# Order of filler tiles in a two-block hybrid kernel: modulation tiles packed before the ends of their stretches, three first projection tiles begun, state-space tiles alternated

### What does this kernel compute?

```python
def first_block(x, c, w_ada, ...):
    c_act = jax.nn.silu(c)
    mod = (c_act @ w_ada[l] + b_ada[l])[:, None, :]            # six modulation vectors of 1024
    shift1, scale1, gate1, shift2, scale2, gate2 = jnp.split(mod, 6, axis=-1)
    h = rms_norm(x, norm1_w[l]) * (1.0 + scale1) + shift1
    x = x + gate1 * hybrid_mixer(h, ...)                       # 4 gated-delta-rule heads, short convolution, w_out
    h = rms_norm(x, norm2_w[l]) * (1.0 + scale2) + shift2
    x = x + gate2 * swiglu(h, w_gate[l], w_up[l], w_down[l])
    return rms_norm(x, norm_f_w)

def _hybrid_layer(x, pre_g, w_in, ...):
    h = _rmsnorm(x, pre_g)
    proj = jnp.einsum('bld,de->ble', h, w_in)
    z_ssm, xbc, dt_raw, q, k, v, f_raw, z_att, g_ssm, g_att = jnp.split(proj, _offsets(IN_SPLITS), axis=-1)
    xbc = jax.nn.silu(_causal_dwconv(xbc, conv_w, conv_b))     # a causal convolution of four taps
    ...
    y = _ssd_chunked(xs, dt, a, b_ssm, c_ssm, d_skip)          # four groups
    ...                                                        # times silu(z_ssm), normalised by group
    o = _forgetting_attention(heads(q), heads(k), heads(v), log_f)
    merged = jax.nn.sigmoid(g_ssm) * p_ssm + jax.nn.sigmoid(g_att) * p_att
    return x + _rmsnorm(jnp.einsum('bld,de->ble', merged, w_out), post_g)
```

### What does the change do?

Five things are moved; no product, tile or copy is added or dropped. (1) `spaced` gives each modulation vector its own share of the dense tiles and keeps the last two tiles of a share free of modulation tiles. (2) Three tiles of the first output projection, not two, are begun (six of their eight quanta) in the filler of the second head pair. (3) Of the eight tiles of the last such vector, three now stand before the sums of the second norm, three between sums and spread, two behind the spread; it was four and four. (4) The tiles behind the first state-space group's own use banks 6, 4, 0, 1, not 6, 0, 1, 7, the next tile begins on bank 7, and the first turn of `xs` into bank 4 waits for the second `z2` tile. (5) In the filler of state-space groups 0 to 2 the convolved `xbc` tiles take turns with the others, one by one.

```diff
--- before.py
+++ after.py
@@ -314,24 +314,30 @@
                 out += [t] + a[n * len(a) // len(ts):(n + 1) * len(a) // len(ts)]
             return out

+        def spaced(ts, *vectors):
+
+            share = [ts[n * len(ts) // len(vectors):(n + 1) * len(ts) // len(vectors)] for n in range(len(vectors))]
+            return [t for part_, a in zip(share, vectors) for t in mixed(part_[:-2], a) + part_[-2:]]
+
         self.weave([2, ("ab_scan",), 26, ("ab_turn",), 4],
                    self.dense([t._replace(bank=b) for t, b in zip(qkv(1) + others(0)[:1], (4, 5, 0, 1))]))
         self.turn = 2
-        self.weave(gdn_steps(0), self.dense(mixed(by_bank(others(0)[1:] + others(1) + qkv(2) + qkv(3)), ada(0) + ada(1))))
-        fill = self.dense(mixed(by_bank(others(2) + others(3)), ada(2)))
+        self.weave(gdn_steps(0), self.dense(spaced(by_bank(others(0)[1:] + others(1) + qkv(2) + qkv(3)), ada(0), ada(1))))
+        fill = self.dense(spaced(by_bank(others(2) + others(3)), ada(2)))
         out1 = by_bank([tile("wout1", mt, mov="b") for mt in range(KD)])
-        two = [self.dense([t]) for t in out1[:2]]
-        self.weave(gdn_steps(1), fill + two[0][:6] + two[1][:6])
-        self.run(two[0][6:] + two[1][6:])
-        self.run(self.dense(out1[2:]))
+        three = [self.dense([t]) for t in out1[:3]]
+        self.weave(gdn_steps(1), fill + [q for t in three for q in t[:6]])
+        self.run([q for t in three for q in t[6:]])
+        self.run(self.dense(out1[3:]))
         late = self.dense(ada(3))
         turned = late[-1][-2:]
         late[-1] = late[-1][:-2]
         self.add(("gain", 2))
-        self.run(late[:4])
+        self.run(late[:3])
         self.add(("norm_sum", "n2"))
-        self.run(late[4:])
+        self.run(late[3:6])
         self.add(("norm_spread", "n2"))
+        self.run(late[6:])
         self.normed("n2")
         mlp = [tile(kind, i, bank=2 * (i % 2) + b) for i in range(KF) for b, kind in enumerate(("gate", "up"))]
         self.run(self.together(mlp[:4]))
@@ -368,11 +374,16 @@
         for n, steps in enumerate(q):
             self.add(*steps, *after.get(n, ()))
         rest = z2(0) + gs(0)
-        self.weave([16, ("dt_turn",), 16], self.dense([t._replace(bank=b) for t, b in zip(rest, (6, 0, 1, 7))]))
-        self.turn = 0
+        self.weave([16, ("dt_turn",), 16], self.dense([t._replace(bank=b) for t, b in zip(rest, (6, 4, 0, 1))]))
+        self.turn = 2
         gates = [tile("ga", mt) for mt in range(KD)]
         own = [[gates.pop(0) for _ in range(n)] for n in EARLY_GATES]
-        for g, ts in enumerate((xbc(1) + own[0] + gs(1), z2(1) + own[1] + xbc(2), z2(2) + own[2] + xbc(3))):
+
+        def in_step(*lists):
+
+            return [t for ts in zip(*lists) for t in ts]
+
+        for g, ts in enumerate((in_step(xbc(1), own[0] + gs(1)), in_step(z2(1) + own[1], xbc(2)), in_step(z2(2) + own[2], xbc(3)))):
             self.weave(ssm_steps(g), in_turn(ts))
         last = in_turn(z2(3) + gs(2, 3))
         branch = self.banked([tile("wbs", mt, mov="b") for mt in range(KD)], (0, 1))
@@ -824,7 +835,7 @@
                 pe.wait_ge("a_ready", nth["rest", "plain", k])
             elif t.kind == "z2" and t.i == 0 and t.j == 0:
                 pe.wait_ge("a_ready", nth["rest", "np", k])
-            elif t.kind == "wout1" and t.i < 2:
+            elif t.kind == "wout1" and t.i < 3:
                 if k < HG:
                     pe.wait_ge("gdn_out", k + 1)
                 else:
@@ -1091,6 +1102,8 @@
                 ins = turn(bank[3][:, cc(t)], BT[:, cc(t)], ident[:])
             ins.then_inc(ev("b_turned"), 1)
             pe.wait_ge("s_skip", 2 * g)
+            if g == 0:
+                pe.wait_ge("z2_silu", 2)
             for u in range(2):
                 for t in range(2):
                     for j in range(2):
```

### Where does the old version spend its time?

One profiled execution on the slowest core, in us unless ns is written; L12 is line 12 of the kernel. 1 busy time (PEld: TensorE's weight loads), 2 busy tenths in 40 slices (PEclk: granted clock), 3 DMA queues, 4 the chain that ended last, 5 costly groups with the idle time before them and its releaser, 6 DMA issues.

```text
span 1440.2 us, 17887 instructions
## 1 busy us (share of the span) xinstructions
PE 1379.2 (96%) x7291; PEld 1114.6 (77%) x7291; DVE 724.3 (50%) x1346; ACT 578.7 (40%) x886; POOL 66.8 (5%) x88
## 2 busy tenths in 40 slices
PE   5999998998999999999999889999999999999998
PEld 4687786786878888888888768888887777777787
DVE  2757443733544333333345773776654555555552
ACT  3642324232333232222233545465424556556431
POOL 3003001300000000000001000000000000000000
PEclk9999999998999999999999999999999999999999
DMA  9343334231613333333333323333234233232411
GB/s 356 87 123 98 103 103 132 76 94 42 222 51 106 100 103 88 102 90 99 94 90 94 96 76 117 95 118 111 73 103 132 84 90 90 74 88 84 144 66 44
DMA packets 215948, 148.99 MB, mean 103 GB/s; under 512 B 8101, under 2 KB 202898, under 8 KB 215354
## 3 DMA queue, kind: packets, MB, share of 16 engines
q1 hardware_dynamic: 210544, 133.48, 31.6%
q10 hardware_dynamic: 5322, 14.36, 2.8%
HBM read 144.07 MB, written 3.75 MB: 103 GB/s over the span
## 4 chain that ended last, share of the span: by engine, by line
PE 85%; DVE 8%; ACT 5%; issue 1%; ACTq 1%; DMA 0%; POOL 0%; DVEq 0%
PE bank L854 23%; PE bank L856 22%; PE bank L855 22%; PE bank L1147 2%; PE bank L1167 2%; PE bank L892 2%; DVE w_lo L1699 1%; PE bank L1006 1%; PE bank L1019 1%; PE bank L1156 1%; ACT w_hi L1258 1%; DVE s_st L1766 1%; PE bank L1193 1%; PE bank L1191 1%; PE bank L1192 1%
## 5 line engine op out<-in xcount | busy, mean ns | idle before, releaser
L1699 DVE TENSOR_TENSOR w_lo<-raw,w_hi 128x1024 fp32r<-128x1024 f32 (+2 forms) x194 | 236.2, 1220 | 359.8 <-ACT w_hi L1258 358.7
L854 PE MATMUL bank<-a_hi,w_hi 128*128 128x512 f32 (+2 forms) x752 | 304.9, 405 | 6.8 <-DVE a_lo L1689 3.1
L855 PE MATMUL bank<-a_lo,w_hi 128*128 128x512 f32 (+2 forms) x752 | 297.0, 395 | 0.0
L856 PE MATMUL bank<-a_hi,w_lo 128*128 128x512 f32 (+2 forms) x752 | 297.0, 395 | 0.0
L854 PE MATMUL bank<-b_hi,w_hi 128*128 128x512 f32 x608 | 246.5, 405 | 13.8 <-DVE s_st L1766 10.3
L856 PE MATMUL bank<-b_hi,w_lo 128*128 128x512 f32 x608 | 239.7, 394 | 0.0
L855 PE MATMUL bank<-b_lo,w_hi 128*128 128x512 f32 x608 | 239.6, 394 | 0.0
L1258 ACT ACTIVATE w_hi<-raw 128x1024 fp32r<-128x1024 f32 (+2 forms) x194 | 200.2, 1035 | 83.0 <-PE bank L856 73.3
L854 PEld LDWEIGHTS bank<-a_hi,w_hi 128*128 128x128 f32 (+2 forms) x752 | 142.4, 189 | 43.3 <-issue 12.1
L856 PEld LDWEIGHTS bank<-a_hi,w_lo 128*128 128x128 f32 (+2 forms) x752 | 142.2, 189 | 32.3 <-issue 0.3
L855 PEld LDWEIGHTS bank<-a_lo,w_hi 128*128 128x128 f32 (+2 forms) x752 | 142.4, 189 | 28.6 <-issue 0.5
(11 more groups left out here) (366 smaller groups left out, 1675.0 us busy)
## 6 DMA issues: line engine op xcount, KB each, us to landing
raw<-in_w_in SPq DMA_DIRECT2D x100, 512.0 KB, 3.7
raw<-in_w_ada SPq DMA_DIRECT2D x24, 512.0 KB, 4.0
raw<-in_w_gate SPq DMA_DIRECT2D x22, 512.0 KB, 3.7
raw<-in_w_up SPq DMA_DIRECT2D x22, 512.0 KB, 3.7
early<-in_w_ada SPq DMA_DIRECT2D x16, 512.0 KB, 11.2
raw<-in_w_down SPq DMA_DIRECT2D x16, 448.0 KB, 3.5
raw<-in_w_out SPq DMA_DIRECT2D x8, 512.0 KB, 4.0
late<-in_w_ada SPq DMA_DIRECT2D x8, 512.0 KB, 8.2
```

The costliest lines, as they stand in the source:

```text
L854: mm(o, hi_k, x_hi, start=t.start and first_k, stop=False)
L855: mm(o, hi_k, x_lo, start=False, stop=False)
L856: last = mm(o, lo_k, x_hi, start=False, stop=t.stop and last_k)
L1699: tt(w_lo[s][:, 0:size], raw[s][:, 0:size], w_hi[q][:, 0:size].bitcast(F32), ALU.subtract).then_inc(ev("w_split"), 1)
```

### How fast was the old version?

| what | value |
|---|---|
| median of 3 runs | 1435.22 us (1435.08 to 1437.21) |
| the profiled execution, its span | 1441.42 us, 1440.2 us |
| TensorE busy (PE) | 1379.2 us, 96% |
| VectorE, ScalarE, GpSimd busy | 724.3, 578.7, 66.8 us |
| mean granted TensorE clock | 0.982 of full speed |
| one dense matmul, 128x128 by 128x512 (L854 to L856), mean | 0.389 to 0.405 us |
| rounding of a weight tile on ScalarE (L1258), mean | 1.035 us |
| remainder of a weight tile on VectorE (L1699), mean | 1.220 us |
| chain of waits that ended last | PE 85%, DVE 8%, ACT 5%, issue 1% |

### What did the forecast say?

TensorE is busy in 1379 of 1440 us, so only its waits and the slow clock behind them can shrink; 6 + 0.8 + 1 = 8 us off 1435.2 gave 1427.5 us, range 1419 to 1436, faster 0.74.

### Faster or slower?

Slower: a run takes 0.72% more time than it did.

| | before | changed |
|---|---|---|
| median | 1437.21 us (1434.77 to 1443.77, 7 runs) | 1450.71 us (1445.94 to 1452.64, 7 runs) |
| ratio to before, 95% interval | 1 | 1.0072, 1.0053 to 1.0091 |
| profiled execution, its span | 1441.42 us, 1440.2 us | 1448.57 us, 1447.3 us |

What follows compares the result with a forecast made beforehand.

Steps and rivals of the forecast that it cites:

- The alternation of tiles: State-space fillers, taken as alternation elsewhere: no wait to remove, so no term in the sum.
- the parts that were to gain 8 us: Packed modulation tiles 6 us, wait before gate and up 0.8 us, clock at the state-space start 1 us.
- the one that the prediction had named for group 0: Group 0: 6.19 us wait for the first tile's last tap, behind the mixing; the fourth tile still needs that bank.
- The packing of the modulation tiles: First block: three waits (2.93, 6.20, 2.15 us) go with two dense tiles behind each vector; net about 6 us gained.
- 2 us of slow clock: Modulation tiles: half clock behind the longest wait goes, estimated at 2 us from the 0.83 granted there.
- late splits: Packed filler: ring of six raw slots reaches fewer tiles ahead; four splits directly behind the tile before cost 2 us.
- The term for the seam: Between head pairs: next pair's squares come from ScalarE, busy behind the same tail; 4 us come back, with slower clock.
- the stated way to slower: Four late splits each stop TensorE 3 us with 2 us of slow clock: about 1441 us; chance of slower 0.09.
- The second norm's order: Before gate and up: the 3.11 us wait shrinks by 0.8 us, two modulation tiles filling it.
- The state-space start: State-space start: 4.12 us bank wait moves to the turn, which waits for s_CT; 1 us gained for the clock.
- The third output projection tile: Before the head outputs: adds filler there, not behind their spread; gives nothing to speak of.

Runs made afterwards that it cites:

- the first four experiments: Changed kernel with alternation undone 0.9994; kernel before with alternation alone 1.0063; changed kernel with banks dealt anew 1.0022; kernel before with packing alone 1.0020.

### Why was the prediction wrong?

It forecast 1427.5 us, 8 us less than before, and the kernel takes 1450.71 us, about 10 us more than before. Two steps failed. The alternation of tiles, which it gave no cost, costs about 10 us by itself. And the parts that were to gain 8 us gained nothing: with the alternation alone undone the kernel stands at a ratio of 0.9994 (0.9979 to 1.0010) to the kernel before.

1. **The alternation of tiles in the state-space fillers is the main cause, and it was given no term.** The prediction asked only whether a wait was there to be removed, found none, and wrote zero; it did not ask which bank wait the new order makes. With the alternation alone undone the kernel takes 1438.87 us (ratio 0.9994), with the alternation alone in the old kernel 1450.35 us (ratio 1.0063). In the trace the stretch of groups 1 to 3 grows from 192.7 to 202.4 us: TensorE has two new waits, 3.87 and 3.32 us, and its idle time grows by 6.65 us in all; its busy time grows by 3.06 us at the same number of matmuls, with a granted clock of 0.76 and 0.81 of full speed behind the waits.
2. **The mechanism was the one that the prediction had named for group 0.** There it saw that a 6.19 us wait comes from a bank whose last tap (a step of the convolution, which reads the bank) stands behind VectorE's mixing of the heads. Before the change only group 0's filler had a convolved tile that early; in groups 1 and 2 the first four tiles were read by ScalarE alone, and TensorE found their banks free. Alternation puts a convolved tile second, its taps behind the mixing, and the fifth tile takes its bank. Where that bank was given to the sixth tile and the order of tiles kept, the ratio fell from 1.0072 to 1.0022 and the stretch to 195.9 us, both waits gone. So 6.5 of the 9.7 us are the bank. The remaining 3.2 us come from smaller waits, 1.40 and 0.96 us of them for the states, which VectorE makes behind the same taps, and 0.83 us for a bank that only this dealing of banks makes late. It isn't a larger number of changes of ScalarE's table (19 in the stretch before, 18 in the changed kernel); whether their places matter beside VectorE's order wasn't separated.
3. **The packing of the modulation tiles was sized at 6 us of gain and gave none.** Its terms were 11.3 us of waits and 2 us of slow clock gained, 4 us lost again at the seam of the two head pairs and 2 us for late splits, weight tiles whose rounding and remainder stand directly behind the tile before; they add up to 7.3 us, which the prediction put as about 6. With the packing alone in the old kernel the ratio was 1.0020 (1.0003 to 1.0037), a small loss. The 11.3 us of waits did go, but that kernel has 23.5 us of idle time in the first block, as before (23.4 us). Three late splits cost 2.5, 0.6 and 0.4 us, 3.5 us against the 2 us taken. Not foreseen were a wait of 3.6 us in the recurrence, where the remainders of three weight tiles in a row (3.50 us of VectorE) stood ahead of the heads' next values, and waits of 1.8 and 1.6 us in the second pair's chain. The term for the seam was sized too small for idle time and clock together. There TensorE reaches the next pair's sums before ScalarE has the squares, and waits 2.94 us with the packing alone and 2.26 us in the changed kernel, with slow matmuls behind. From the last pair's spread to the next pair's first product of keys the kernel before takes 28.8 us, the kernel with the packing alone 29.1 us and the changed one 28.9 us. Two other executions of the changed kernel's code for this seam took 25.8 and 27.3 us at the same wait, so how much comes back depends on the clock of the execution.
4. **Late splits were not the key, though they were the stated way to slower.** The prediction let four of them stop TensorE for 3 us each with 2 us of slow clock and came to about 1441 us; its own terms (1427.2 + 20 - 2) give 1445 us. With the tiles spread evenly and the last two dense tiles free, no wait for a remainder is left in the filler and the ratio is still 1.0019 (1.0004 to 1.0035). What the two packings share is that no modulation tile fills the end of a head pair and that TensorE reaches the next pair's sums before ScalarE has the squares (a wait of 2.94 us in both). The clock differs too: no run of the kernel with the packing alone had a mean granted clock above 0.981, where 8 of 25 runs of the kernel before had 0.984 or 0.985, and none of the evenly spread one above 0.982, where 7 of 17 had 0.985 to 0.987. But the changed kernel with the alternation undone is packed too and reached 0.987. What makes the 0.2% isn't shown.
5. **The second norm's order was forecast as 0.8 us less and gave no gain.** The wait before gate and up fell from 3.11 to 2.00 us, but with three modulation tiles ahead, not four, the column sums now wait 1.27 us for ScalarE's last square: 3.27 us of waits against 3.11. From the first of these tiles to the first product of gate and up it took 11.28 us in the changed kernel, 9.36 us before. The same code took 9.46 us in the kernel with the alternation undone and 11.95 us in the one with its banks dealt anew, so the size varies from execution to execution; no run isolates it.
6. **The state-space start went as forecast in its mechanism.** The bank wait of 4.12 us went and moved to the group's turn, where the wait grew from 1.01 to 4.03 us; a wait for a remainder of 1.82 us appeared, which was not forecast, and the tap wait fell from 6.19 to 4.53 us. The stretch from gate and up to this tap wait is 1.2 us shorter (447.2 us against 448.4), forecast was 1 us. The kernel with the packing alone, which has the old order there, came out as short (446.9 us), so the gain isn't proven.
7. **The third output projection tile**, begun before the head outputs, left the two waits for their remainders as they were (1.83 and 1.81 us, before 1.83 and 1.70), as forecast.

### What carries over to other kernels?

Before filler is reordered, write down for each tile who reads its bank, what stands ahead of that reader in its engine's order, and which later tile takes the bank; a tile read by an engine that is about to do a long piece of serial work should be followed by that piece's length in other banks. The Trainium skill says in Perfetto Trace Analysis, Matmuls, that independent matmul groups "should rotate through different PSUM banks so the ACT/DVE evacuation of one overlaps the next group's matmuls"; this case's trace agrees: in the old order, with three banks in rotation, TensorE idled for 0.69 of 192.69 us. It adds that rotating isn't enough where the evacuation, the reading of a bank by ScalarE or VectorE, is held up: in the new order TensorE waited 3.87 us in group 1 with the same three banks in rotation. A removed wait counts only as far as the next engine in the chain is ready: with the modulation tiles packed and nothing else changed 11.3 us of waits were removed from the first block, and its idle time went from 23.4 to 23.5 us.

### What did the runs show of the hardware?

- TensorE's clock fell to its lower level behind some waits well under 4 us and not behind others, and the time it stayed there varied at the same code. In the first block of the changed kernel the granted clock was 0.64 of full speed from 104 to 108 us, behind a wait of 2.47 us; in the kernel before it stayed at 1.00 behind one of 2.93 us (at 174.98 us). At the seam of the head pairs of the changed kernel, behind a wait of 2.26 us that ended at 234.22 us, it was 0.50 (1.2 GHz) from 236 to 248 us: column sums and dense matmuls ran there, and the dense ones took 0.63 us each, against 0.39 us, until 248.13 us, 14 us after the wait. In the kernel with the alternation undone, with the same code and the same wait there, the last dense matmul of 0.63 us ended 6 us after the wait. After the 6.20 us wait at this seam before the change the fast form was back within 6 us too. Busy time by stretch of the changed kernel there, the granted clock in the third column from the end:

```profile
220.00:240.00 20.00, 17.74 (x87) 15.06 (x87) 11.28 (x18) 9.27 (x16) 3.65 (x3) 0.87 0.41 105
240.00:260.00 20.00, 20.00 (x113) 16.48 (x114) 11.60 (x28) 7.06 (x13) 3.17 (x3) 0.79 0.37 106
```

- The same code took 363.45 us in one execution and 359.25 us in another (the first block of the kernel before, and of the kernel with the alternation alone), with 23.4 and 23.9 us of idle time: busy time differs by 4.7 us (340.05 and 335.32 us) at the same number of matmuls, with a mean granted clock of 0.96 and 0.97. Whole runs fall into two groups in the same way: of the 25 runs of the kernel before beside the first four experiments, 8 took 1434.8 to 1437.7 us at a mean granted clock of 0.984 or 0.985, and 17 took 1440.1 to 1442.9 us at 0.979 to 0.983. A single trace can't settle 0.2% here.
- A change of ScalarE's table took 1.28 us each time (59 in the kernel before and 59 in the changed one). The Trainium skill gives about 1283 ns for the load (ScalarE: Activation LUTs, What ACT_TABLE_LOAD costs), and the trace agrees; the further 1380 ns of drain that it adds for each switch isn't seen: the load starts 0.01 us behind the end of the activation before, and the next activation starts 1.30 us after the load does. ScalarE's timeline of the changed kernel:

```profile
905.62 1.05 ACT L1271 ACTIVATE w_hi<-raw 128x1024 fp32r<-128x1024 f32 x1
906.68 1.28 ACT L1392 ACT_TABLE_LOAD   x1
907.98 0.60 ACT L1392 ACTIVATE s_sz<-bank 128x512 f32<-128x512 f32 x1
```
